# Low halves and one token sum of an up-projection moved from VectorE to GpSimd in a decoder step

**Profiler page.** One profiled execution on the slowest core, in us unless ns is written; L12 is line 12 of the kernel. 1 busy time (PEld: TensorE's weight loads), 2 busy tenths in 40 slices (PEclk: granted clock), 3 DMA queues, 4 the chain that ended last, 5 costly groups with the idle time before them and its releaser, 6 DMA issues.

```text
span 1671.6 us, 41519 instructions
## 1 busy us (share of the span) xinstructions
PE 1547.4 (93%) x17667; PEld 1203.9 (72%) x17667; DVE 1144.1 (68%) x2451; ACT 732.5 (44%) x1281; POOL 273.0 (16%) x189
## 2 busy tenths in 40 slices
PE   6999999988999797898779999699999999999998
PEld 4576666654667576666657976588888888888887
DVE  3699999996667656777642788888888886200046
ACT  4733222114578446666563223455555554322100
POOL 3322111003221111112213000000000001221100
PEclk9999999997999788888999999899999999999999
DMA  8123122334430203000105111012122221921001
GB/s 305 49 77 128 50 61 78 102 102 147 143 113 20 71 3 128 23 22 23 54 3 193 76 55 51 26 54 73 64 90 77 84 95 65 352 76 52 26 29 77
DMA packets 53418, 138.84 MB, mean 83 GB/s; under 512 B 17650, under 2 KB 24562, under 8 KB 45394
## 3 DMA queue, kind: packets, MB, share of 16 engines
q1 hardware_dynamic: 52146, 135.13, 23.4%
q0 software_dynamic: 1088, 1.05, 0.2%
HBM read 106.44 MB, written 29.72 MB: 81 GB/s over the span
## 4 chain that ended last, share of the span: by engine, by line
PE 66%; DVE 25%; ACT 5%; issue 3%; SPq 1%; DMA 0%; DVEq 0%; ACTq 0%
PE bank L2599 62%; DVE arena L3003 12%; PE bank L2762 2%; DVE arena L3023 1%; PE bank L1073 1%; PE bank L1018 1%; DVE arena L2963 1%; DVE arena L3039 1%; DVE arena L2275 1%; DVE arena L3021 1%; DVE arena L3024 1%; ACT L1447 0%; DVE arena L3017 0%; DVE arena L2278 0%; PE bank L1977 0%
## 5 line engine op out<-in xcount | busy, mean ns | idle before, releaser
L2599 PE MATMUL bank<-arena 64*64 64x64 f32 (+11 forms) x16960 | 1463.2, 281 | 104.2 <-ACT arena L1420 19.3
L2599 PEld LDWEIGHTS bank<-arena 128*128 128x128 f16 (+7 forms) x16960 | 1126.6, 122 | 439.9 <-issue 133.1
L3115 POOL TENSOR_TENSOR arena<-arena 128x2048 f16<-128x2048 f32 x33 | 134.6, 4081 | 400.7 <-ACT arena L2805 388.6
L3003 DVE TENSOR_SCALAR_CACHE_REDUCE arena<-arena 128x384 bf16<-128x384 f32 (+6 forms) x231 | 196.9, 917 | 1.2
L2804 ACT ACTIVATE arena<-arena 128x2048 f16<-128x2048 f32 x33 | 62.9, 1905 | 162.3 <-PE bank L2599 136.0
L2821 ACT ACTIVATE arena<-bank 128x352 f32<-128x352 f32 x72 | 33.2, 462 | 187.4 <-PE bank L2599 187.4
L1824 POOL TENSOR_TENSOR arena<-arena 128x512 f32<-128x512 f32 x40 | 54.2, 1363 | 256.7 <-PE bank L2599 126.7
L2457 POOL COPY arena<-arena 128x2 f32<-128x2 f32 x22 | 22.5, 1022 | 441.8 <-DVE arena L2397 331.9
L2428 DVE COPY arena<-bank 128x256 f32<-128x256 f32 x4 | 1.7, 425 | 121.5 <-PE bank L2599 121.5
L2189 ACT ACTIVATE arena<-bank 128x264 f32<-128x264 f32 x114 | 43.6, 390 | 83.8 <-PE bank L2599 83.8
L2305 DVE SCALAR_TENSOR_TENSOR arena<-arena 128x1024 f16<-128x1024 f32 x76 | 77.7, 1085 | 3.0 <-ACT arena L2131 3.0
(11 more groups left out here) (290 smaller groups left out, 1432.7 us busy)
## 6 DMA issues: line engine op xcount, KB each, us to landing
arena<-slabs SPq DMA_DIRECT2D x53, 1024.0 KB, 4.8
arena<-kcache SPq DMA_DIRECT2D x32, 256.0 KB, 2.9
arena<-vcache SPq DMA_DIRECT2D x32, 256.0 KB, 2.9
prw<-arena SPq DMA_DIRECT2D x42, 176.0 KB, 1.9
hd<-arena SPq DMA_DIRECT2D x11, 528.0 KB, 2.7
arena<-xt SPq DMA_DIRECT2D x4, 1056.0 KB, 8.5
x1d<-arena SPq DMA_DIRECT2D x8, 512.0 KB, 2.6
arena<-x1d SPq DMA_DIRECT2D x1, 4096.0 KB, 19.2
```

Of the source, the lines that this page charges most:

```text
L2599: return nc.tensor.matmul(out, lhsT, rhs, start=start, stop=stop, skip_group_check=True)
L3003: last = dve.tensor_scalar(junk, a, s, None, op, ALU.add, accum_out=cnt[:, k:k + 1])
L3115: pool.tensor_tensor(WL[r].rearrange("p a b -> p (a b)"), STG[s], WH[r].rearrange("p a b -> p (a b)"), ALU.subtract).then_inc(slab_lo, 1)
```

**Old kernel.**

- median of three runs: 1675.0 us (1673.33 to 1679.13)
- profiled execution: 1673.33 us, its span 1671.6 us
- granted TensorE clock, mean: 0.956
- busy: PE, PEld: 1547.4 us (93%), 1203.9 us (72%)
- busy: DVE, ACT, POOL: 1144.1 us (68%), 732.5 us (44%), 273.0 us (16%)
- chain that ended last: PE 66%, DVE 25%, ACT 5%, issue 3%

**Computes.**

```python
    mix = jnp.concatenate([rw_out, att_out], axis=-1) @ w_out
    x = layer_norm(DEEPNORM_ALPHA * x + mix, ln1_g, ln1_b)
    up = x @ ffn_w_up
    u_conv, u_lin = up[..., :D_FF], up[..., D_FF:]
    padded = jnp.concatenate([conv_prev.astype(up.dtype), u_conv], axis=1)
    conv = sum(padded[:, j:j + T] * ffn_conv_w[j] for j in range(CONV_W)) + ffn_conv_b
    h = jax.nn.silu(conv) * u_lin
    x = layer_norm(DEEPNORM_ALPHA * x + h @ ffn_w_down, ln2_g, ln2_b)
```

**Modification.** The low half of slab 2 goes from VectorE to GpSimd (`split`, with ScalarE scaling the staging buffer in place). The third token sum t3 and its low half go from VectorE to GpSimd, with semaphores of their own (t3f_ready, t3_hi, t3_lo); the sum is started behind that split. `up_lo` of every slab from 3 on goes to GpSimd. ScalarE takes the high halves of t1, t2 and t3 all in plain slab 0, ahead of its SiLU, and the high halves of slab 3 in slab 1. On VectorE the low half of t4 now stands ahead of the weight sums of slab 4. The mathematics of the sums is the same.

```diff
@@ -1875,9 +1875,9 @@
         assert UB0 + 4 * UPW + 2 * TOK + FT * 2 * (NB + 1) + 24 <= END and (HSPILL - 8) * TOK <= UB0 - UP0
         x1d = nc.dram_tensor("x1d", [TOK, DM], F32, kind="Internal").ap()
         hd = nc.dram_tensor("hd", [HSPILL, P, TOK], F32, kind="Internal").ap()
-        h_out = sem("h_out")
+        h_out, tp_chain = sem("h_out"), sem("tp_chain")
         h_in = [sem(f"h_in{q}") for q in range(3)]
-        tf_ready, t_hi, t_lo = (sem(n) for n in ("tf_ready", "t_hi", "t_lo"))
+        tf_ready, t3f_ready, t_hi, t3_hi, t_lo, t3_lo = (sem(n) for n in ("tf_ready", "t3f_ready", "t_hi", "t3_hi", "t_lo", "t3_lo"))
         part_filled, part_read, q_ready, c22_ready = (sem(n) for n in ("part_filled", "part_read", "q_ready", "c22_ready"))
         sums_ready, uw_hi, uw_lo, h_ready = (sem(n) for n in ("sums_ready", "uw_hi", "uw_lo", "h_ready"))
         resid_in, ln1_in, ln2_in = sem("resid_in"), sem("ln1_in"), sem("ln2_in")
@@ -1999,8 +1999,10 @@
                         pe.wait_ge(uw_lo, 3 * i + c // 2 + 1)
                     if c == 6:
                         pe.wait_ge(slab_lo, SL_UP + f + 1)
-                    if i == 0 and c in (1, 3, 5):
-                        pe.wait_ge(t_lo, (2, 3, 4)[c // 2])
+                    if i == 0 and c == 1:
+                        pe.wait_ge(t3_lo, 1)
+                    if i == 0 and c in (2, 3, 5):
+                        pe.wait_ge(t_lo, (1, 2, None, 3)[c - 2])
                     for n in range(2):
                         if c < 4:
                             b = open_bank(pe, (name + "up", f, n))
@@ -2104,15 +2106,11 @@
                     b = wait_job(act, ("t1", t, q))
                     act.activation(XH[:, 4 * q:4 * q + 4, P * t:P * t + tn],
                                    b.rearrange("p (k t) -> p k t", k=4)[:, :, 0:tn], ACT.Copy, scale=XS).then_inc(x1_hi, 1)
-            w = SL_UP + 2
-            act.wait_ge(slab_in[w % NSTAGE], 16 * (w // NSTAGE + 1))
-            slab_free(act, w - NRING)
-            act.activation(WH[w % NRING].rearrange("p a b -> p (a b)"), STG[w % NSTAGE], ACT.Copy, scale=WSC).then_inc(slab_hi, 1)
-            act.sem_inc(slab_scaled, 1)
+            split(SL_UP + 2)
 
             def token_hi(q):
-                act.wait_ge(tf_ready, (1, 2, 3, 4)[q])
-                act.activation(TH[q], TF[(0, 1, 2, 0)[q]], ACT.Copy).then_inc(t_hi, 1)
+                act.wait_ge(t3f_ready if q == 2 else tf_ready, 1 if q == 2 else (1, 2, None, 3)[q])
+                act.activation(TH[q], TF[(0, 1, 2, 0)[q]], ACT.Copy).then_inc(t3_hi if q == 2 else t_hi, 1)
 
             def up_scale(f):
                 w = SL_UP + f
@@ -2158,8 +2156,8 @@
                                        ACT.Copy, scale=UN).then_inc(freed["act"], 1)
                 if f == 0:
                     token_hi(0)
-                if f == 1:
                     token_hi(1)
+                    token_hi(2)
                 if f == 2:
                     token_hi(3)
                 if f:
@@ -2171,9 +2169,8 @@
                 act.activation(HH[f], HF[:, f % 2, :], ACT.Copy, scale=XS).then_inc(hh_ready, 1)
                 if f == 0:
                     up_scale(UP_PLAIN)
-                    token_hi(2)
+                if f == 1:
                     up_hi(UP_PLAIN)
-                if f == 1:
                     up_scale(UP_PLAIN + 1)
                 if f == 2:
                     up_hi(UP_PLAIN + 1)
@@ -2295,16 +2292,6 @@
                 link(dve.scalar_tensor_tensor(a21, a11, 1.0, a21, ALU.mult, ALU.subtract))
                 dve.sem_inc(sums_ready, 1)
 
-            def up_lo(f):
-                for g, (c0, c1) in enumerate(UP_GROUPS):
-                    if g < 3:
-                        dve.wait_ge(uw_hi, 3 * (f - UP_PLAIN) + g + 1)
-                    else:
-                        dve.wait_ge(slab_hi, SL_UP + f + 1)
-                    s = slice(512 * c0, 512 * c1)
-                    dve.scalar_tensor_tensor(UWL[f % 2][:, s], up_source(f, g), 1.0, UWH[f % 2][:, s], ALU.mult,
-                                             ALU.subtract).then_inc(uw_lo if g < 3 else slab_lo, 1)
-
             def up_conv(f):
                 u = UPB[:, f % 2, :]
                 link(dve.tensor_scalar(T1[:, 0:UPW - 2], u[:, 0:UPW - 2], CW[:, 0, f:f + 1], CW[:, 3, f:f + 1], ALU.mult, ALU.add))
@@ -2323,11 +2310,6 @@
             token_sum(0, ((quarter(XH, 0, 1), quarter(XH, 0, 0)), (quarter(XL, 0, 1), ALU.add), (quarter(XL, 0, 0), ALU.subtract)))
             dve.wait_ge(tf_ready, 1)
             token_sum(1, ((quarter(XH, 1, 1), TF[0]), (quarter(XL, 1, 1), ALU.add)))
-            w = SL_UP + 2
-            dve.wait_ge(slab_lo, w)
-            dve.wait_ge(slab_hi, w + 1)
-            dve.scalar_tensor_tensor(WL[w % NRING].rearrange("p a b -> p (a b)"), STG[w % NSTAGE], WSC,
-                                     WH[w % NRING].rearrange("p a b -> p (a b)"), ALU.mult, ALU.subtract).then_inc(slab_lo, 1)
             for f in range(UP_PLAIN):
                 w, u = SL_UP + f, UPB[:, f % 2, :]
                 if f >= 2:
@@ -2354,18 +2336,12 @@
                 if f == 0:
                     token_lo(0, 0, 1)
                     up_sums(UP_PLAIN)
-                    dve.wait_ge(tf_ready, 2)
-                    token_sum(2, ((TF[1], quarter(XH, 0, 0)), (quarter(XL, 0, 0), ALU.subtract)))
-                    up_lo(UP_PLAIN)
-                    token_lo(2, 2, 2)
                 if f == 1:
-                    token_lo(1, 1, 3)
-                    dve.wait_ge(t_lo, 3)
+                    token_lo(1, 1, 2)
+                    dve.wait_ge(t_lo, 2)
                     token_sum(0, ((quarter(XH, 1, 0), TF[1]), (quarter(XL, 1, 0), ALU.add)))
+                    token_lo(3, 0, 3)
                     up_sums(UP_PLAIN + 1)
-                    token_lo(3, 0, 4)
-                if f == 2:
-                    up_lo(UP_PLAIN + 1)
 
             def up_h(f):
                 dve.wait_ge(silu_ready, f + 1)
@@ -2414,8 +2390,6 @@
                 emptied(dve, ("dup", f, 1))
                 dve.wait_ge(c22_ready, i + 1)
                 up_conv(f)
-                if f + 2 < FT:
-                    up_lo(f + 2)
             up_h(FT - 1)
             up_hl(FT - 1)
             dve.wait_ge(resid_in, 16 * 5)
@@ -2444,10 +2418,35 @@
             return a[:, T + 2:UPW].rearrange("p (b x) -> p b x", x=NT + 2)[:, :, 0:NT]
 
         def late_gpsimd(pool, split):
+            chain = [0]
+
+            def pool_link(ins):
+                chain[0] += 1
+                ins.then_inc(tp_chain, 1)
+                pool.wait_ge(tp_chain, chain[0])
+
             split(SL_OUT + 2)
             split(SL_OUT + 3)
             split(SL_UP)
             split(SL_UP + 1)
+            split(SL_UP + 2)
+            pool.wait_ge(x1_out, 16 * (TQ + 1))
+            emptied(pool, ("t1", TQ, 1))
+            quarter = lambda a, k, t: a[:, 4 * k:4 * k + 4, TH2 * t:TH2 * t + TH2]
+            pool_link(pool.tensor_tensor(TF[2], quarter(XH, 1, 1), quarter(XH, 0, 1), ALU.subtract))
+            pool_link(pool.tensor_tensor(TF[2], TF[2], quarter(XL, 1, 1), ALU.add))
+            pool.tensor_tensor(TF[2], TF[2], quarter(XL, 0, 1), ALU.subtract).then_inc(t3f_ready, 1)
+
+            def up_lo(f):
+                for g, (c0, c1) in enumerate(UP_GROUPS):
+                    if g < 3:
+                        pool.wait_ge(uw_hi, 3 * (f - UP_PLAIN) + g + 1)
+                    else:
+                        pool.wait_ge(slab_hi, SL_UP + f + 1)
+                    s = slice(512 * c0, 512 * c1)
+                    pool.tensor_tensor(UWL[f % 2][:, s], up_source(f, g), UWH[f % 2][:, s],
+                                       ALU.subtract).then_inc(uw_lo if g < 3 else slab_lo, 1)
+
             for f in range(FT):
                 u = UPB[:, f % 2, :]
                 if f < UP_PLAIN:
@@ -2456,8 +2455,12 @@
                     pool.wait_ge(c22_ready, f - UP_PLAIN + 1)
                 pool.tensor_copy(CN[:, f, 0:2], u[:, T:T + 2])
                 pool.tensor_copy(CN[:, f, 2:].rearrange("p (b x) -> p b x", x=2), sampled_up(u, NT, 2)).then_inc(cn_ready, 1)
+                if f == 0:
+                    pool.wait_ge(t3_hi, 1)
+                    pool.tensor_tensor(THL[2], TF[2], TH[2], ALU.subtract).then_inc(t3_lo, 1)
+                if 0 < f < FT - 2:
+                    up_lo(f + 2)
                 if f == FT - 2:
-                    pool.wait_ge(slab_lo, SL_DN)
                     split(SL_DN)
             for w in range(SL_DN + 1, NSLAB):
                 split(w)
```

**Outcome.** The edit cost 0.69% of the run time.

| | before | after |
|---|---|---|
| median | 1674.16 us (five runs, 1673.33 to 1679.13) | 1686.72 us (five runs, 1684.39 to 1689.89) |
| ratio after/before | | 1.0069, 95% interval 1.0052 to 1.0087 |
| profiled span | 1671.6 us | 1684.4 us |
| GpSimd busy | 273.0 us | 504.5 us |
| VectorE busy | 1144.1 us | 1180.4 us |

A forecast was written before the change was run, and what follows sets the result against it. TensorE was taken to bound the up-projection without a gap, leaving only its entry, where it waits for VectorE's bank. Relief of 12.2 us less 5.3 us delay made TensorE resume 6.9 us earlier: 1668 us, between 1660 and 1676.

The forecast's parts named there:

- the price of GpSimd's passes to VectorE: Entry to the up-projection: GpSimd's three token-sum passes, about 4.2 us each, were priced with no holding up of VectorE.
- where the time is decided: Up-projection: TensorE has no gap in the stage proper; only the entry counts, 12.51 us idle until VectorE frees a bank.
- the delay of the first SiLU: Ahead of the plain slabs: first SiLU at 1018.3 instead of 1013.06, 5.3 us later, behind GpSimd's late third token sum.
- the net relief behind the first SiLU: Plain slabs, from first SiLU on: VectorE loses 14.2 us of work, gains about 2 waiting for ScalarE's cast; net 12.2.
- The sum: Entry to the up-projection: TensorE resumes at 1063.7 - 12.2 + 5.3 = 1056.8, 6.9 us earlier.
- The other side: Third token sum: GpSimd takes 9 us a pass instead of 4.2, first SiLU 14 us later still, 1682 us; slower 0.10.
- The clock: TensorE after the entry's idle stretch: about 7.5 us of idling remain, still enough to drop the clock, so nothing gained.

**Why the prediction was wrong.**

The prediction was a gain of 6.9 us, to 1668 us; the kernel took 1686.72 us, 12.6 us more than the 1674.16 before. The step that failed is the price of GpSimd's passes to VectorE: the prediction let them run beside VectorE's work and cost it nothing, and they held it up by 19.3 us ahead of the first SiLU alone.

**The main cause.** While GpSimd runs an elementwise pass that reads SBUF, VectorE's passes with two SBUF operands stand still, and the other way round; the two engines take turns, a whole instruction each. (An SBUF operand is one that lies in the on-chip working memory, and not in a PSUM bank.) Work moved from VectorE to GpSimd is then not off VectorE's path: a 128x2112 pass took VectorE 2.36 us itself, and on GpSimd it holds VectorE up for about 3.9. The third token sum moreover was two passes on VectorE and is three on GpSimd. With three such passes added to the kernel before, on data that nothing reads, VectorE's passes of 2.36 us grew to 6.2 us, TensorE resumed 11.6 us later, and the kernel took 1687.36 us against 1676.93. With eight memsets in their place, GpSimd busy for 15.28 us but reading nothing, the same passes kept 2.36 us and the kernel took 1677.93 us against the same 1676.93. With the passes of the third token sum and its low half cut to 8 of 528 columns in the changed kernel, all else kept, it took 1674.55 us against 1676.93 for the kernel before on that chip. The two engines need not read the same arrays: from slab 3 on GpSimd's low halves read weights and their sums, VectorE's convolution reads the up-projection's outputs, and its two-input passes still took 3.08 us in place of 1.33.

This is what the Trainium skill says in "SBUF — State Buffer", section "Who interferes with whom": a VectorE instruction with two SBUF inputs contends with a GpSimd instruction that reads SBUF, not with one that only writes it. Both halves of the sentence agree with the runs, 6.23 us beside the sums and 2.36 us beside the memsets. Of VectorE in its modes that use both ports, which the section says a copy can enter, it says that the engine that issues first has the shared ports for its whole instruction and the other one "fully blocks"; a copy of 16 elements a partition agrees, with 4.16 us in place of 0.17.

**Right: where the time is decided.** The prediction said that TensorE has no gap from slab 3 on, and that only the entry counts, where TensorE idles for a bank that VectorE frees behind the SiLU of plain slab 2. Both held: TensorE was busy 50.00 of 50 us in the later slabs with the change too, and all of the loss but scatter lies ahead of the moment when it resumes: from there to the end it was 607.9 us before and 607.4 after. With only the low halves of slabs 3 to 21 on GpSimd the kernel took 1675.21 us against 1675.32, though two of VectorE's convolution passes a slab grew from 1.33 to 3.08 us.

**Failed: the delay of the first SiLU.** It was put at 5.3 us, by pricing GpSimd's chain alone: 4.07 us for the split, three passes of 4.2, then ScalarE's cast and table load, with VectorE's convolution ending earlier than it did. Measured from the start of ScalarE's high half of slab 2, the first SiLU went from 18.49 to 35.58 us, 17.1 later, and it waited for VectorE's convolution, not for the cast. VectorE's list ahead of it was shorter by the split's 2.28 us and longer by 19.3 us of waiting, where the prediction had none. GpSimd's own passes were sized rightly (about 4.1 us of work each); that each is recorded with 6.2 us is the 2.1 us that it waited for VectorE.

**Failed: the net relief behind the first SiLU.** It was put at 12.2 us, 14.2 us of work taken from VectorE less 2.0 for the last cast. Measured, 6.35 us: from 50.66 to 44.31. Three passes of plain slab 1, 2.36 us by themselves, took 4.29, 4.17 and 4.16 us beside the low halves of slab 3, 5.5 us in all, which is nearly all of the 5.85 us that were missing. In the changed kernel with those low halves back on VectorE, two of these three passes took 2.36 us again and the third 2.35. With the third sum's work cut away the stretch behind the SiLU was the same (65.80 less 21.47 is 44.33 us), so this part belongs to the low halves.

**The sum.** +5.3 and -12.2 became +17.1 and -6.35: +10.7 us at the moment when TensorE resumes. The rest of the 12.6 us by medians lies inside the scatter of the runs; the interval of the ratio, 1.0052 to 1.0087, is 8.7 to 14.6 us. Moving the low halves of slabs 3 to 21 neither made the loss nor took any of it away: with them back on VectorE and the rest of the change kept, the kernel took 1688.58 us against 1675.32.

**The other side was named with a wrong mechanism.** The prediction's strongest slower case had GpSimd take 9 us a pass and the SiLU wait for it, 1682 us. GpSimd took 6.2, and the SiLU waited for VectorE. Putting ScalarE's third cast behind the first SiLU again, which would have cured that case, left the kernel at 1688.91 us against 1676.93: the SiLU came 3.8 us earlier, and TensorE resumed at 79.98 us from the start, where it had been at 79.89. The waiting only moved to another pass of VectorE.

**The clock.** The prediction expected an idle stretch of 7.5 us that still drops TensorE's clock, with no gain or loss from that. The stretch was 16.81 us in place of 12.51, and the low clock behind it cost no more than before: in the first 5 us after resuming 0.72 of 2.4 GHz was granted, a mix of the levels 1.2 and 2.4 GHz, where the kernel before was granted 0.61. No run had a stretch as short as 7.5 us there, so that part of the step stays untested.

**What to carry to other kernels.**

Before moving elementwise work from VectorE to GpSimd, look at what VectorE does in the same moments. If those are passes with two SBUF operands and VectorE is on the path, price the move at about what GpSimd needs for the pass (here 4.1 us, of which VectorE lost 3.9) against what VectorE needed (2.36), not at zero. By these runs the place for such work is where VectorE reads PSUM, idles, or has time to spare: nothing was lost in the later slabs, where TensorE set the pace. That the move gains anything there no run showed. The sign in a timeline is a pass that grew by the length of another engine's instruction and ends with it, or its own time behind it.

**What the runs showed of the hardware.**

- Exclusion is by instruction and strictly in turn while both engines have work: 6.19 us on GpSimd and 6.23 us on VectorE, for passes that need about 4.1 and 2.36 us. A copy of 16 elements a partition waited out a whole GpSimd pass, 4.16 us. Another pass with one operand, a TENSOR_SCALAR of 128x1072, took 1.97 us in place of 0.83 beside GpSimd's low halves.
- VectorE passes with one operand in PSUM and one in SBUF were not touched: two in 0.77 us beside GpSimd's low halves, as before.
- Memsets on GpSimd (1.9 us each for 128x2112 fp32) left two-input VectorE passes alone, but held up a one-input copy, 1.24 us in place of 0.17. That agrees with the Trainium skill, "SBUF — State Buffer", section "Who interferes with whom", by which a copy can run in a mode that uses both ports and then contends with GpSimd.
- Busy time includes such waiting: VectorE's rose by 36.3 us with 80 instructions fewer.
